# Reordering the output-projection stage of a hybrid decoder layer: two row blocks share the weight pass, transposes and transfers are placed anew

## The diff under test

TensorE makes blocks 0 and 1 together for all eight k, where before it made blocks 0 to 2 together for the first five k and then block 0 alone for the last three. The transposes of `hn` move to other steps: block 0 after step (b 2, k 5), block 1 after (3, 1), and from then on block b - 1 after (b, 6). On the queue the two gains g_out and g_up and the small rows of the convolution go ahead of w_o's row 3; both residual blocks go ahead of row 5. VectorE waits for g_up ahead of its first low part. ScalarE and VectorE make both first parts of w_up ahead of the chain of block 0 (before: after those of blocks 0 and 1). `high` and `low` of a block move behind the chain of the block, or of the next one. The table load of ScalarE goes ahead of the copies of w_o.

```diff
--- before.py
+++ after.py
@@ -617,19 +617,18 @@
 
             hold(p_unit, ENDS[J_OUT - 1])
             hold(d_mrg, 8 * NG)
+            broadcast(g_out, "g_post_mix", g_in[0])
+            broadcast(g_up, "g_pre_ffn", g_up_in)
+            up_rows(0, None)
             load(row(w_o, 3))
+            x_block(0)
             load(row(w_o, 4))
-            up_rows(0, None)
-            broadcast(g_out, "g_post_mix", g_in[0])
-            load(row(w_o, 5))
-            x_block(0)
-            load(row(w_o, 6))
-            broadcast(g_up, "g_pre_ffn", g_up_in)
-            load(row(w_o, 7))
             x_block(1)
+            for k in range(5, KD):
+                load(row(w_o, k))
+            broadcast(g_ple, "g_post_ple", g_in[2])
             load(tall(w_up, 0))
             load(tall(w_up, FF))
-            broadcast(g_ple, "g_post_ple", g_in[2])
             for b in range(NBK):
                 hold(d_x1, b + 1)
                 sp.dma_start(spilled(x1_spill, b), x1[b % 2][0:block_rows(b), :]).then_inc(x1_out[b % 2], 16)
@@ -1104,10 +1103,12 @@
                     src = turn[:, 512 * j:512 * j + 512].rearrange("p (k n) -> p k n", n=P)[:, :, 0:block_rows(b)]
                     s_.activation(dst[:, 4 * j:4 * j + 4, span(b)], src, ACT.Copy).then_inc(a_hx, 1)
 
+            tables("natural_log_exp_and_others")
             for k in range(1, KD):
                 whi_to(wout[k][0], ENDS[J_OUT])
             rows(0)
-            tables("natural_log_exp_and_others")
+            whi()
+            whi()
             act.wait_ge(d_eps, 2)
 
             def out_chain(b):
@@ -1115,16 +1116,18 @@
                 r = block_rows(b)
                 act.wait_ge(p_o, b + 1)
                 summed_squares(out_pair(b)[0:r, :], junk1, N_OUT + b, r, a_no)
-                if b:
-                    high(b - 1, bh, b - 1)
                 act.wait_ge(d_x1, b + 1)
                 summed_squares(x1[b % 2][0:r, :], junk1, N_X + b, r, a_nx)
 
-            for b in range(NBK):
+            out_chain(0)
+            out_chain(1)
+            high(0, bh, 0)
+            out_chain(2)
+            high(1, bh, 1)
+            high(2, bh, 2)
+            for b in range(3, NBK):
                 out_chain(b)
-                if b < 2:
-                    whi()
-            high(NBK - 1, bh, NBK - 1)
+                high(b, bh, b)
             for i in range(2 * NG):
                 act.wait_ge(p_p, i + 1)
                 gr, k = i // 2, i % 2
@@ -1569,10 +1572,12 @@
                     v.tensor_tensor(lo[:, 4 * j:4 * j + 4, span(b)], src, f(hi[:, 4 * j:4 * j + 4, span(b)]), ALU.subtract).then_inc(done, 1)
 
             v.memset(st[:, 100:101], EPS).then_inc(d_eps, 1)
+            dve.wait_ge(g_up_in, 16)
             for k in range(1, KD):
                 wlo_to(*wout[k])
+            wlo()
+            wlo()
             dve.wait_ge(g_in[0], 16)
-            dve.wait_ge(g_up_in, 16)
 
             def out_chain(b):
 
@@ -1587,8 +1592,6 @@
                 dve.wait_ge(xb_in[b % 2], 16 * (b // 2 + 1))
                 dve.wait_ge(d_nrm, b + 1)
                 v.tensor_tensor(x, x, xb[b % 2][0:r, :], ALU.add).then_inc(d_x1, 1)
-                if b:
-                    low(b - 1, bh, bl, b - 1, d_bl)
                 dve.wait_ge(a_nx, b + 1)
                 then(root(N_X + b, r))
                 if b >= 2:
@@ -1596,11 +1599,15 @@
                 v.scalar_tensor_tensor(out=hn[b % 2][0:r, :], in0=x, scalar=scale_of(N_X + b, r), in1=g_up[0:r, :],
                                        op0=ALU.mult, op1=ALU.mult).then_inc(d_h, 1)
 
-            for b in range(NBK):
+            out_chain(0)
+            out_chain(1)
+            low(0, bh, bl, 0, d_bl)
+            out_chain(2)
+            low(1, bh, bl, 1, d_bl)
+            low(2, bh, bl, 2, d_bl)
+            for b in range(3, NBK):
                 out_chain(b)
-                if b < 2:
-                    wlo()
-            low(NBK - 1, bh, bl, NBK - 1, d_bl)
+                low(b, bh, bl, b, d_bl)
 
             def p_low(i):
 
@@ -2177,9 +2184,6 @@
                     if k % 4 == 3:
                         ins.then_inc(p_tx, 1)
 
-            TOGETHER = 5
-            H_TURN = {(3, 2): 0, (3, 7): 1, (4, 5): 2, (5, 3): 3, (6, 1): 4, (6, 7): 5, (7, 6): 6, (8, 6): 7}
-
             def h_turn(b):
                 x_turn(b, b, hn[b % 2], (d_h, b + 1), (d_bl, 2 * b) if b else (a_m, mis.at()))
 
@@ -2198,26 +2202,26 @@
                 if k == KD - 1:
                     ins.then_inc(p_o, 1)
 
-            for k in range(TOGETHER):
+            for k in range(KD):
                 begin_job()
                 pe.wait_ge(d_mrg, NG * k + NG)
-                for b in range(3):
+                for b in range(2):
                     if b and k == 0:
                         pe.wait_ge(d_unit, WIDE0)
                     out_rows(b, k)
-                if k == 4:
+                if k == 3:
                     rows_turned()
-            for k in range(TOGETHER, KD):
-                begin_job()
-                pe.wait_ge(d_mrg, NG * k + NG)
-                out_rows(0, k)
-            for b in range(1, NBK):
+            for b in range(2, NBK):
                 if b >= 3:
                     pe.wait_ge(d_nrm, b - 2)
-                for k in range(TOGETHER if b < 3 else 0, KD):
+                for k in range(KD):
                     out_rows(b, k)
-                    if (b, k) in H_TURN:
-                        h_turn(H_TURN[b, k])
+                    if b == 2 and k == 5:
+                        h_turn(0)
+                    if b == 3 and k == 1:
+                        h_turn(1)
+                    if b >= 3 and k == 6:
+                        h_turn(b - 1)
 
             xlo = Count()
             xlo.base = 2 * NC4
```

## The program it belongs to

```python
merged = jax.nn.sigmoid(ga) * y_a + jax.nn.sigmoid(gb) * y_b
x = x + rms_norm(merged @ w_o, g_post_mix)                 # output projection, the stage of the change
up, ffn_state = causal_dwconv(rms_norm(x, g_pre_ffn) @ w_up, ffn_prev, w_conv_f, b_conv_f)
gate, val = jnp.split(up, 2, axis=-1)
x = x + rms_norm((jax.nn.gelu(gate) * val) @ w_down, g_post_ffn)
```

## Baseline

| | before |
|---|---|
| median of 3 runs | 1874.16 us (1874.16 to 1875.35) |
| profiled execution, own time | 1874.16 us |
| its span in the trace | 1872.5 us |
| TensorE busy | 1807.7 us (97%) |
| VectorE busy | 1029.8 us (55%) |
| ScalarE busy | 592.9 us (32%) |
| share of the chain that ended last | PE 85%, DVE 7%, ACT 4% |

### One profiled run, no edit

One profiled execution on the slowest core, in us unless ns is written; L12 is line 12 of the kernel. 1 busy time (PEld: TensorE's weight loads), 2 busy tenths in 40 slices (PEclk: granted clock), 3 DMA queues, 4 the chain that ended last, 5 costly groups with the idle time before them and its releaser, 6 DMA issues.

```text
span 1872.5 us, 30277 instructions
## 1 busy us (share of the span) xinstructions
PE 1807.7 (97%) x10838; PEld 1698.8 (91%) x10838; DVE 1029.8 (55%) x1926; ACT 592.9 (32%) x1048; POOL 36.7 (2%) x34
## 2 busy tenths in 40 slices
PE   5899999999999999999999999999999999988997
PEld 5788998998899889978899999999999999987885
DVE  5255236325424545656666656766756666675564
ACT  5335334434433452244321121111111111143664
POOL 1000000000000000000100000000000000022000
PEclk8999999999999999999999999999999999998999
DMA  4221221131122133354111111111111111133332
GB/s 152 77 61 56 75 80 50 63 94 53 52 87 65 44 109 106 128 181 130 53 58 36 46 46 46 46 46 40 47 40 46 46 34 57 36 116 122 113 118 73
DMA packets 160927, 137.08 MB, mean 73 GB/s; under 512 B 11934, under 2 KB 140282, under 8 KB 160826
## 3 DMA queue, kind: packets, MB, share of 16 engines
q1 hardware_dynamic: 149882, 130.89, 22.3%
q10 hardware_dynamic: 10944, 4.90, 0.9%
HBM read 108.57 MB, written 27.18 MB: 72 GB/s over the span
## 4 chain that ended last, share of the span: by engine, by line
PE 85%; DVE 7%; ACT 4%; issue 2%; DMA 1%; SPq 1%; DVEq 0%; ACTq 0%
PE pair L1850 15%; PE pair L1852 15%; PE pair L1851 14%; PE pair L1921 9%; PE pair L1923 8%; PE pair L1922 8%; PE pair L2191 6%; PE pair L1875 4%; PE pair L2075 2%; PE pair L2046 2%; ACT junk L1095 1%; ACT L822 1%; DMA raw<-in_w_o 1%; PE pair L1976 1%; DVE cout L1344 1%
## 5 line engine op out<-in xcount | busy, mean ns | idle before, releaser
L1921 PE MATMUL pair<-xh,wh 128*128 128x384 f32 (+1 forms) x960 | 340.3, 354 | 1.7 <-DVE xl L1322 1.7
L1850 PE MATMUL pair<-bh,wh 128*128 128x384 f32 (+1 forms) x1008 | 333.0, 330 | 0.6 <-DVE wl L1290 0.6
L1852 PE MATMUL pair<-bh,wl 128*128 128x384 f32 (+1 forms) x1008 | 328.9, 326 | 0.0
L1851 PE MATMUL pair<-bl,wh 128*128 128x384 f32 (+1 forms) x1008 | 328.7, 326 | 0.0
L1923 PE MATMUL pair<-xh,wl 128*128 128x384 f32 (+1 forms) x960 | 316.8, 330 | 0.0
L1922 PE MATMUL pair<-xl,wh 128*128 128x384 f32 (+1 forms) x960 | 316.6, 330 | 0.0
L1290 DVE TENSOR_TENSOR wl<-raw,wh 128x1024 fp32r<-128x1024 f32 x112 | 137.0, 1223 | 155.0 <-ACT wh L803 154.8
L1921 PEld LDWEIGHTS pair<-xh,wh 128*128 128x128 f32 x960 | 182.9, 191 | 16.3 <-issue 12.6
L1850 PEld LDWEIGHTS pair<-bh,wh 128*128 128x128 f32 x1008 | 189.3, 188 | 1.9 <-DVE wl L1290 0.9
L1851 PEld LDWEIGHTS pair<-bl,wh 128*128 128x128 f32 x1008 | 189.5, 188 | 0.0
L1852 PEld LDWEIGHTS pair<-bh,wl 128*128 128x128 f32 x1008 | 189.3, 188 | 0.0
(11 more groups left out here) (239 smaller groups left out, 2610.6 us busy)
## 6 DMA issues: line engine op xcount, KB each, us to landing
raw<-in_w_up SPq DMA_DIRECT2D x88, 256.0 KB, 3.2
raw<-in_w_in SPq DMA_DIRECT2D x80, 256.0 KB, 3.2
raw<-in_w_down SPq DMA_DIRECT2D x44, 256.0 KB, 2.6
gat<-gate_spill SPq DMA_DIRECT2D x16, 544.0 KB, 4.5
x_spill<-x SPq DMA_DIRECT2D x16, 512.0 KB, 2.9
gate_spill<-stg SPq DMA_DIRECT2D x32, 192.0 KB, 1.9
xn<-in_x_prompt SPq DMA_DIRECT2D x8, 512.0 KB, 8.0
pk<-in_cache_k SPq DMA_DIRECT2D x64, 64.0 KB, 1.8
```

The source lines that it names most:

```text
L1850: t_.matmul(b, h, xhi, start=(i == 0), stop=False)
L1851: t_.matmul(b, h, xlo, start=False, stop=False)
L1852: ins = t_.matmul(b, l, xhi, start=False, stop=(i == n - 1))
L1921: t_.matmul(b, h, xhi, start=(k == 0), stop=False, skip_group_check=True)
```

## Expected

TensorE was taken to bound the stage at full granted clock, with about 1.1 us to win. 7 us for late weights plus 9.4 for transposes, less 1.1 of existing waits, gave +15 us: 1889 us, range 1881 to 1898.

## On the chip

New time over old: 1.0081, so slower.

| | before | changed |
|---|---|---|
| median | 1874.75 us (4 runs, 1874.16 to 1875.35) | 1890.70 us (4 runs, 1887.15 to 1891.95) |
| ratio, 95% interval | | 1.0081 [1.0068, 1.0093] |
| profiled execution, span | 1872.5 us | 1890.4 us |
| first to last product with w_o high | 793.2 to 899.4, 106.2 us | 794.9 to 916.1, 121.2 us |

The kernel became 15.95 us slower. The spans of the two profiled executions lie 17.9 us apart: 15.0 us of that lie in the output projection, 1.7 ahead of it and 1.2 behind it. The 1.7 us arise where the change touches nothing: from 704 to 712 us the granted clock was 0.79, where it was 1.00 before. Times of the two traces are therefore compared from the first product with w_o, 793.2 before and 794.9 after.

A forecast was written before the change was run, and what follows sets the result against it.

The forecast's parts named there:

- The sum forecast for the stage: Output projection: 7 us for weights plus 9.4 for transposes, less 1.1 of waits already there, giving +15 us.
- the first 16 steps: Shared pass over w_o: step 16 ends near 823.8 us instead of 816.7, so 7 us lost.
- the old wait: TensorE in the output projection before the change: 1.1 us of waits already there, taken off the total.
- the late weights: Shared pass over w_o: rows of w_o come later and TensorE has less work to bridge this, 7 us lost.
- The feed of the weights: Low parts of w_o: VectorE waits for g_up until 801.5 to 802 us, moving row 3 by about 5.5 us.
- meets less traffic later: Loads of w_o up to row 7: at 3.7 us a load, row 7 comes at about 821 us.
- The transposes: Transposes of hn: waits of 3.8 us for block 0, 2.4 block 1, 1.2 block 2, about 2 later; 9.4 together.
- The chain of block 0: Behind w_up's first parts: starts at about 826.3 us, not 822.5, and takes 9.35 us to hn.
- the later transposes: After block 2: seven steps (9.6 to 9.8 us) behind their block, hardly the chain's length; about 2 us in all.
- The way to no slowdown: Output projection: broadcasts land by 797 us, row 7 by 815, transposes find hn ready; 1873.5 us; within 0.2% had chance 0.05.

## Looking back

### Why the prediction was right, and where two of its steps missed

**The main cause of the slowdown.** The kernel took 1890.70 us instead of 1874.75 because the change makes TensorE, which was busy all through the output projection, wait. A step is one block of 128 rows by one of the eight rows of w_o, and the low part of a row of w_o has to be made before its steps. Three parts of the change cost time, measured by adding them one by one to the old kernel. (1) VectorE waits for the gain g_up ahead of the first low part of w_o: with the new order of transfers alone the kernel took 1874.58 us, with this wait as well 1880.84, so 6.3 us. (2) Two blocks instead of three share the pass over w_o: 1884.69 us, 3.9 more, within overlapping intervals, with 2.9 more in the trace of the stage. (3) The transposes of blocks 0 to 2 stand earlier, with `high` and `low` placed anew and w_up's first parts ahead of the chains that make `hn`: the whole change, 1890.70 us, 6.0 more. The parts are not independent: with the wait of (1) alone taken out of the changed kernel it took 1885.85 us, 4.85 less, and TensorE still waited 5.6 us for weights. In (3) w_up's parts cost time only together with the early transposes: ahead of the chains but with the old transposes the kernel took 1884.67 us, no more than without them there; made later in the changed kernel, which then took 1888.21 us, they gave back 2.5 us of the stage. How the remaining 3.5 us of (3) divide between the places of the transposes and those of `high` and `low` was not tried apart. The trace of the changed kernel shows that the places of `low` have a share: hn of blocks 1 and 2 was ready at 845.71 and 854.38 us, before TensorE was done with the steps ahead of their transposes (846.48 and 854.99), and what these transposes then waited for was `low` of the block before, which frees the banks `turn`.

**The total.** Forecast were 1889 us and a range of 1881 to 1898; 1890.70 came out. The sum forecast for the stage was +15.3 us, and the stage took 15.0 us more (121.2 us against 106.2, from the first to the last product with w_o's high part). That they lie so close is partly luck, as three errors cancel. One is in the sum itself. It let the first 16 steps end at 816.7 us in the old kernel, but at 1.40 us each from 793.2 they end at 815.6. The 816.7 already holds the old wait of 1.1 us, and the sum took that wait off once more; by its own figures it comes to 16.4 us. Against that the late weights cost 8.5 us, with the old wait taken off (7 forecast), and the transposes with the lower clock 6.5 (9.4 forecast).

**The feed of the weights: the mechanism right, the size too small.** It was said that the broadcast of g_up would hold the first low part and, through the two buffers `raw` that w_o arrives in, every later row. The trace shows just that: VectorE idle 5.13 us until g_up had landed, TensorE 6.19 us until row 1 was split. Row 3's load was issued 9.1 us behind the first product instead of 4.0, so 5.1 us later (5.5 forecast). The 16th step ended 32.0 us behind the first product (row 7's first matmul at 824.13, two steps of 1.37, less 794.9) instead of 22.4: 9.6 us, or 8.5 without the old wait. The step that failed is that row 7 "meets less traffic later". Its load took 4.94 us, where 3.7 was put in, after 3.21 and 3.57 in the two loops before, and the row was ready 29.2 us behind the first product, not 27.8. While it loaded, the broadcast of g_ple ran as well, which the new order issues right behind it (817.28 us). That this broadcast is the reason was not tried: no run took it away, and in two other kernels with the same order the load took 4.02 and 3.85 us.

**The transposes, forecast 9.4 us of waits: too large.** The chain of block 0 (two sums of squares, with gains and residual, up to hn) did start behind w_up's second part, 34.1 us behind the first product (33.1 forecast). The waits were 2.97 us for block 0 (3.8 forecast), 0.58 for block 1 (2.4) and 0.73 for block 2 (1.2): 4.3 us. The 2 us forecast for the later transposes did not come; that term is the second step that failed. The chain of waits shows them follow their steps at once:

```profile
856.79 10.93 PE pair L2195 x48
867.71 0.90 PE pair L1882 x8
868.61 10.93 PE pair L2195 x48
879.54 0.92 PE pair L1882 x8
```

Eight steps take 10.93 us, so seven take 9.56, and the chain of block 0 took 9.30 from first square to the end of hn (828.95 to 838.25): it fits by 0.26 us. The forecast set 9.6 to 9.8 against 9.35 and still counted a wait, which its own numbers did not give.

**The clock, which the sum left out.** Behind the 6.19 us without work the granted clock was 0.75 from 804 to 812 us. The first matmuls there start 0.43 us apart, against 0.23 later, so they ran at the lower of the two levels, 1.2 GHz, before 2.4 GHz came back. Of that 2 us nothing was lost, as TensorE then still waited 1.17 us for row 7. Behind the 2.97 us ahead of the first transpose the clock was 0.80 from 838.4 to 847.1 us, which is 1.7 us (8.7 times 0.20). Part of that stood in the place of block 1's wait, which is why that wait was only 0.58 us: with VectorE's wait for g_up taken out, the clock stayed at 1.00 behind the wait for block 0, and block 1's transpose waited 2.17 us, near the 2.4 forecast. The page TensorE: Matmul & The Clock Gate of the Trainium skill, in its section "What's actually happening", says that the throttled state is the default and activity releases it; the trace agrees, with 0.43 us a matmul behind the gap and 0.23 later on.

**The other side.** The way to no slowdown named in the forecast was that the broadcasts land within the first steps. The order of transfers alone, where nothing waits for the broadcasts so early, indeed took 1874.58 us; with VectorE waiting, g_up landed 7.8 us behind the first product, where two blocks of row 0 bridge 2.7.

### What to carry to other kernels

Where an engine is busy all through a stage, a reordering around it has almost nothing to win, and each new wait of that engine tends to be paid at the end: here 15.0 us in the stage. Add up the work that is at hand until the slowest input of the stage comes, here steps per row of weights, before making the shared pass shallower. A wait in an engine's list holds everything behind it in that list, so a wait for a tile belongs just ahead of its first use, not ahead of work that feeds another engine. Put a consumer as many steps behind its producer as the chain between them takes in the trace, counted from when the chain really starts; behind late weights it starts later.

### What was not expected of the hardware

The length of a gap did not settle what the clock did. After TensorE's gap of 2.97 us in the changed kernel the granted clock was 0.80 in the 8.7 us that followed. After a gap of 3.00 us, in the changed kernel without the wait for g_up, it stayed at 1.00 for the next 6.6 us, and then fell to 0.50 behind a gap of 2.17 us. By stretch of this second trace (us of the stretch; busy us and instructions of PE, PEld, DVE, ACT, POOL; granted clock; transfer share; GB/s):

```profile
831.30:834.00 2.70, 2.64 (x16) 2.33 (x17) 2.46 (x7) 0.00 (x0) 0.00 (x0) 1.00 0.04 15
834.00:838.00 4.00, 3.94 (x18) 2.92 (x16) 2.08 (x6) 3.14 (x7) 0.00 (x0) 1.00 0.58 185
...
840.10:842.00 1.90, 1.89 (x9) 1.90 (x10) 1.79 (x4) 0.00 (x0) 0.00 (x0) 0.50 0.00 0
```

After a gap of 2.02 us, in the kernel with only the transfers reordered, it was 0.88 from 818 to 832 us, while a gap of 1.08 us in the kernel before left it at 1.00. And executions differ where no code differs: the stage began between 790.8 and 796.6 us in the eight traces, behind the same code. In the kernel before and the changed one the granted clock from 700 to 720 us was 1.00 and 0.91. Differences of 2 us between medians of four runs are thus better read inside the stage than from the total.
